# A fused three-layer forward pass: the q norm's sums of squares on VectorE, one gate step later

**Trace summary.** The page is one execution under the profiler, slowest core; times in us unless marked ns, Lnnn a source line. Parts: engine busy times, 40 slices in busy tenths (PEclk is TensorE's granted clock), DMA queues, the critical chain, the costliest instruction groups (busy, mean ns, idle before and its releaser), DMA issues.

```text
span 3186.5 us, 41674 instructions
## 1 busy us (share of the span) xinstructions
PE 3165.8 (99%) x17284; PEld 2647.2 (83%) x17284; DVE 1886.4 (59%) x2063; ACT 1494.4 (47%) x1867; POOL 105.0 (3%) x109
## 2 busy tenths in 40 slices
PE   9999999999999999999999999999999999999998
PEld 7788888888888888888888888888888888888887
DVE  7686555455555646666555555665566655555556
ACT  6655544434444544454444444455444544444443
POOL 2330000000000000000000000000000000000000
PEclk9999999999999999999999999999999999999999
DMA  6564565666666555656665565645545566666564
GB/s 219 155 187 146 194 207 194 199 198 204 198 198 198 192 185 185 211 190 192 189 195 186 185 199 182 215 168 171 176 162 198 198 196 188 192 191 194 186 188 159
DMA packets 221641, 603.20 MB, mean 189 GB/s; under 512 B 16027, under 2 KB 21580, under 8 KB 220620
## 3 DMA queue, kind: packets, MB, share of 16 engines
q1 hardware_dynamic: 217740, 592.40, 58.0%
q10 hardware_dynamic: 3712, 8.13, 0.7%
HBM read 589.91 MB, written 2.65 MB: 186 GB/s over the span
## 4 chain that ended last, share of the span: by engine, by line
PE 95%; DVE 2%; POOL 1%; ACT 1%; issue 0%; DVEq 0%; POOLq 0%; ACTq 0%
PE PS L2616 72%; PE PS L2682 13%; PE PS L2685 7%; PE PS L2713 1%; DVE LO L1485 1%; PE PS L2739 0%; PE PS L2640 0%; DVE LANE L1708 0%; PE PS L2712 0%; POOL LANE L2428 0%; PE PS L2756 0%; PE PS L3146 0%; POOL ST L2405 0%; DVE XR L2116 0%; POOL LANE L2431 0%
## 5 line engine op out<-in xcount | busy, mean ns | idle before, releaser
L1485 DVE TENSOR_TENSOR LO<-RAW,HI 128x1024 fp32r<-128x1024 f32 (+1 forms) x1104 | 1336.8, 1222 | 1102.0 <-ACT HI L768 1095.6
L768 ACT ACTIVATE HI<-RAW 128x1024 fp32r<-128x1024 f32 (+1 forms) x1104 | 1142.9, 1050 | 1190.9 <-PE PS L2616 906.8
L2616 PE MATMUL PS<-HI,KPA 128*128 128x512 f32 x3520 | 984.7, 394 | 2.3 <-ACT HI L768 1.4
L2616 PE MATMUL PS<-HI,KPB 128*128 128x512 f32 x3392 | 922.0, 390 | 0.0
L2616 PEld LDWEIGHTS PS<-HI,KPA 128*128 128x128 f32 x3520 | 651.5, 188 | 142.5 <-ACT HI L768 4.8
L2616 PEld LDWEIGHTS PS<-HI,KPB 128*128 128x128 f32 x3392 | 633.1, 188 | 129.5 <-DVE ACC L2054 0.3
L2616 PE MATMUL PS<-LO,KPA 128*128 128x512 f32 x1760 | 547.6, 391 | 1.4 <-DVE LO L1485 0.9
L2616 PE MATMUL PS<-LO,KPB 128*128 128x512 f32 x1696 | 524.2, 389 | 0.0
L2682 PE MATMUL PS<-KPA,HI 128*128 128x512 f32 x1792 | 427.4, 391 | 0.0
L2616 PEld LDWEIGHTS PS<-LO,KPA 128*128 128x128 f32 x1760 | 330.5, 188 | 73.8 <-DVE LO L1485 2.7
L2682 PEld LDWEIGHTS PS<-KPA,HI 128*128 128x128 f32 x1792 | 330.1, 188 | 64.6
(11 more groups left out here) (300 smaller groups left out, 1247.5 us busy)
## 6 DMA issues: line engine op xcount, KB each, us to landing
RAW<-in_w_up SPq DMA_DIRECT2D x128, 1024.0 KB, 5.5
RAW<-in_w_down SPq DMA_DIRECT2D x128, 1024.0 KB, 5.6
RAW<-in_w_qkv SPq DMA_DIRECT2D x48, 1024.0 KB, 5.4
RAW<-in_w_ff_gate SPq DMA_DIRECT2D x88, 512.0 KB, 3.8
RAW<-in_w_ff_up SPq DMA_DIRECT2D x88, 512.0 KB, 4.7
RAW<-in_w_ff_down SPq DMA_DIRECT2D x44, 1024.0 KB, 5.6
RAW<-in_w_in_ab SPq DMA_DIRECT2D x40, 1024.0 KB, 5.0
RAW<-in_w_in SPq DMA_DIRECT2D x16, 1024.0 KB, 5.1
```

The source lines that it names most:

```text
L768: e.activation(HI[plan.slot[s]][:, 0:w], RAW[:, d % NRAW, j, 0:w], ACT.Copy).then_inc(S("hi_made"), 1)
L1485: e.tensor_tensor(LO[h][:, 0:w], RAW[:, d % NRAW, j, 0:w], HI[h][:, 0:w].bitcast(F32), ALU.subtract).then_inc(S("lo_made"), 1)
L2616: ins = e.matmul(PS[:, b + j, 0:cw], l, r[h][:, 512 * j:512 * j + cw], start=(i == 0 and part == 0), stop=(last and part == 2))
```

**Starting point.**

| | before |
|---|---|
| median of three runs | 3189.76 us |
| profiled execution, own time | 3188.34 us |
| its span | 3186.5 us |
| TensorE matmul busy | 3165.8 us (99%) |
| VectorE busy | 1886.4 us (59%) |
| ScalarE busy | 1494.4 us (47%) |
| GpSimd busy | 105.0 us (3%) |
| HBM | 186 GB/s over the span |
| mean granted TensorE clock | 0.998 |

**Reference program.**

```python
q, k, v, u = split(rmsnorm(x, ln1_g) @ w_in)
q = rmsnorm(q.reshape(256, 16, 64), q_norm_g)     # per head: sum of squares over 64, then the root
k = rmsnorm(k.reshape(256, 4, 64), k_norm_g)
y_attn = sliding_window_attention(q, k, v, sinks, rel_bias)
y = gelu(state_space_scan(u))                     # the scan: four chunks in each of two lanes
y_ssm = y * sigmoid(y @ w_glu)                    # the gate: eight steps over w_glu
x = x + concat(rmsnorm(y_attn), rmsnorm(y_ssm)) @ w_out
```

**Change tried.** On VectorE, `q_norm` yields once before its two reductions and means, and twice rather than three times after them. The reductions come behind the lanes of the second step of `glu` rather than of the first: after the first lane's last scan, its turn back and the second lane's last turn. The later multiplication of q by the roots stays in its step. No other engine's program is touched.

```diff
         def q_norm():
+            yield
             for t in range(2):
                 q.wait_ge(S("q_squared"), t + 1)
                 e.tensor_reduce(sqs[:, 16 * t:16 * t + 16], heads(SQQ[t], 16), X, ALU.add).then_inc(S("q_summed"), 1)
             for t in range(2):
                 q.wait_ge(S("q_summed"), t + 1)
                 mean(f"q{t}", sqs[:, 16 * t:16 * t + 16], 64, EPS)
-            for _ in range(3):
+            for _ in range(2):
                 yield
             for t in range(2):
                 q.wait_ge(S("root_made"), ROOT[f"q{t}"])
```

**Outcome.** Run time stayed within half a per cent, up by 0.17%.

The changed kernel takes 3194.07 us (median of 21 runs, 3192.89 to 3195.04) where the kernel before takes 3188.87 us (median of 21 runs beside it): a ratio of 1.0017, 95% interval 1.0011 to 1.0023. That is 5.2 us slower, with an interval of 3.5 to 7.3 us.

What follows compares the result with a forecast made beforehand. TensorE, busy 99%, was taken as the bound. Resuming 5.7 to 6.8 us later, less the vanishing 0.57 us wait, with the clock left open, netted about +5.9 us: forecast 3195.7 us, range 3193.0 to 3198.5.

Steps and rivals of the forecast that it cites:

- TensorE is the bound, so its wait is paid in full: TensorE, busy 99% of the span: any wait of its own counts in full; it already waits 2.82 us for the first lane's last state.
- The strongest case for the other side: Later waits absorb half the delay and the clock recovers sooner: about 3191.5 us, no measurable slowdown; no separate chance given.
- Taking the reductions from ahead of the first lane's last scan gains only 0.9 us: On VectorE, 2 x 1.21 us leave the scan's front, but GpSimd's first combining must end first: scan at about 175.75.
- Root q0 holds the state: GpSimd's fixed order runs root q0 before the last state; its mean now comes near 182.1, so the root starts at 182.4.
- nearly over: Before the change, GpSimd's root q0 (3.95 us) was almost finished when VectorE's turn back ended; L2428 waited only 0.27 us.
- The root takes 2.90 to 3.95 us, so TensorE resumes 5.7 to 6.8 us late: Root q0 ends between 185.3 and 186.3, the state follows, and TensorE resumes at about 187.1 to 188.2 instead of 181.36.
- TensorE's wait of 0.57 us for the second lane's state vanishes: On TensorE, the second lane's wait of 0.57 us disappears behind the longer first wait.
- The clock may add or return one or two: TensorE's clock after the longer stall may shift the time by one or two us; the product took 1.91 us after the wait, 1.09 otherwise.
- The sum of +5.9 us: Net slowdown predicted for the whole kernel, about 5.9 us, with everything behind the state moving alike.
- the 0.2%: Bound at 3196.1 us for the whole kernel: slower by more had chance 0.42, within it 0.54, faster 0.04.

**Why the prediction was right.**

The time rises by 5.2 us (3188.87 to 3194.07 us; ratio 1.0017, interval 1.0011 to 1.0023), and the main cause is the order on GpSimd. There root q0 (the power that turns the mean square of q's first half of the tokens into its factor) stands ahead of the last state of the scan's first lane. The change makes q0's mean late, GpSimd idles 6.66 us for it, spends 3.94 us on the root, and only then makes the state for which TensorE waits: 9.63 us instead of 2.82.

Point by point. Times "behind the first turn" count from VectorE's turn of the first lane's last chunk, a step that is alike in all kernels:

- **TensorE is the bound, so its wait is paid in full.** Right. TensorE is 99% busy before and after. A delay of 6.0 us behind the second lane's product is still there at the end of the traces (5.9 us, from the same starting point); no later wait absorbs more than about 0.1 us of it. The strongest case for the other side, that half would be absorbed, did not happen.
- **Taking the reductions from ahead of the first lane's last scan gains only 0.9 us, since GpSimd's combining has to end first.** Right: 0.8 us. The scan starts 4.01 us behind the first turn instead of 4.78, after a wait of 1.44 us for GpSimd.
- **Root q0 holds the state.** Right, and shown from both sides. With GpSimd's roots moved one step later as well, the changed kernel took 3188.82 us against 3188.74 for the kernel before, and the wait was 2.02 us. With the means alone moved (0.25 us of VectorE's work, both reductions in their old place), the kernel took 3192.19 us and the wait was 7.89 us. With only the second half of the tokens late, so that root q0 kept its early mean, it took 3188.36 us. Of the traces' 5.9 us, 4.2 come with the means alone; the other 1.7 come from the two reductions that now stand ahead of the mean. One reading was slightly off: the prediction has root q0 "nearly over" at the end of the turn back in the kernel before, but it had ended 0.2 us earlier (179.52 against 179.70), so it held nothing there. With the roots alone moved the state comes no sooner (7.88 us behind the first turn, 7.90 before).
- **The root takes 2.90 to 3.95 us, so TensorE resumes 5.7 to 6.8 us late.** Right, at the upper end: 3.94 us and 6.8 us. The root began beside VectorE's split, as before the change, so the longer of the two durations was the one to take.
- **TensorE's wait of 0.57 us for the second lane's state vanishes.** Right: the second lane's product shows none. This and a slightly shorter stretch of half clock bring 6.8 down to 6.0 us.
- **The clock may add or return one or two.** It returned about 0.2 us: the last matmuls at the half clock (1.2 GHz) start 5.3 us behind the first lane's product after the long wait (194.10 - 188.79), 5.7 after the short one (187.10 - 181.36).

That the traces too come to 5.9 us is in part luck: the prediction's own terms, 5.7 to 6.8 less 0.57, have their middle at 5.7, and the measured 6.8 was brought down by a clock term left open. The sum of +5.9 us stood against a middle of 3189.76 us, the median of the first three runs; over 21 runs that middle is 3188.87. The difference of 5.2 us is 0.7 below the sum, inside its interval (3.5 to 7.3). The forecast of 3195.7 us is 1.6 us too high; the lower middle accounts for 0.9 of that. The rise of 0.17% lies within the 0.2% to which the prediction gave the larger chance (0.54).

What the prediction did not say is why the gain of 0.8 us at the scan would be worth nothing even without the root in the way. In the kernel with late reductions and late roots TensorE reached the second lane's product sooner and waited 3.86 us there instead of 0.57. The product began 17.67 us behind the first turn, against 17.87 before: the second lane's own chain sets that point. There the late reductions do cost something of their own, since VectorE starts the second lane's scan 1.4 us after GpSimd has made it ready.

**What to carry to other kernels.**

When work on one engine is made later, look up who waits for its result and what stands behind that waiter in its own engine's order: here 0.25 us of VectorE's work, moved one step, cost 3.45 us, because GpSimd, busy for 3% of the span, had a critical state queued behind the root. Move a producer and its consumer in one go, or keep the consumer behind what is critical. And a wait that gets shorter is worth something only if the next wait on the same engine does not grow by as much.

**What the runs showed of the hardware.**

**A wait does not always cost the clock.** In the kernel before, TensorE's wait of 2.82 us was followed by half clock. In the kernel with the roots alone moved, a wait of 2.80 us at the same place was not: the same product took 1.09 us instead of 1.91. The windows' columns are: us, busy time (count) of PE, PEld, DVE, ACT, POOL, granted clock, DMA share, GB/s. The first line is the kernel before, the second the one with moved roots.

```profile
181.00:187.00 6.00, 5.64 (x82) 5.47 (x83) 4.50 (x12) 2.54 (x4) 5.49 (x5) 0.50 0.46 156
```

```profile
181.00:187.00 6.00, 5.12 (x124) 4.74 (x124) 4.49 (x12) 2.54 (x4) 5.49 (x5) 1.00 0.41 140
```

The second kernel did not keep the gain: at full clock it came to the next wait sooner (3.26 us against 0.57), and the clock fell there (0.72 in the mean from 189 to 195 us). In the kernel before, the slow stretch lay between the two products, where it cost nothing, since the second lane's chain sets the second product's start (17.87 us behind the first turn there, 17.85 here). In the kernel with moved roots it lay behind the second product, where nothing hid it. From the first turn to the end its trace takes 3016.1 us against 3014.6. The medians are only 0.7 us apart, within the noise, and with one trace of each kernel it isn't shown whether the clock falls at the same wait in every execution. What decides between the two was not tried.

**GpSimd and VectorE slow each other in some pairs only.** After the change root q0, a power over 128x16, took 3.94 us and began beside VectorE's split (L1485); root q1, of the same shape, took 2.90 beside the scan and the turn back. Behind the end of the split, at 184.30, VectorE stood idle and root q0 still ran for 2.77 us, so the scan and the turn back can have cost root q1 little, about 0.1 us at most. GpSimd's combining took 0.74 us when the reductions ran beside it in the kernel before, and 1.52 us after the change, with the split beside it, which took 1.37 us itself instead of 1.22:

```profile
173.50 0.74 POOL L2420 TENSOR_TENSOR LANE<-LANE,LANE 128x256 f32<-128x256 f32 x1
```

```profile
173.69 1.37 DVE L1485 TENSOR_TENSOR LO<-RAW,HI 128x1024 fp32r<-128x1024 f32 x1
```

By an estimate from these durations, without these 0.8 us the scan would have gained twice as much (some 1.6 us); the rest of the 2.3 us that the two reductions took ahead of it would go to the combining itself, which used to run beside them. The Trainium skill, "GPSIMD Engine Reference", section 1 (Specifications), says that GpSimd shares its SBUF interfaces with VectorE and contends with VectorE's instructions in a two-port mode or with two SBUF inputs. The split agrees (0.74 to 1.52 us); the scan, which reads a decay and a lane, and the turn back, which reads a table and a lane, show no such stretch of the root (2.90 us). The Trainium skill, "PSUM — Partial Sum Buffer", section "Engine vs sequencer instructions", says that GpSimd's queue is strictly first in, first out; this case's trace agrees: the first lane's state, ready by 179.5 us on VectorE's side, started at 187.21, right behind the root.
